# First half tiles of heads 1 and 2 among the first conditioning groups, in a decoder step on eight cores

## What was changed

The first halves (`c == 0`) of the tiles `ka`, `va`, `kr`, `vr` of heads 1 and 2, eight halves in all, move between half groups of `ada` 6, 3 and 7. They accumulate in a turn bank, ScalarE copies each to a `part` buffer, and once the second half is accumulated VectorE adds the two into the tile. The row groups between the tiles are dealt out anew (`FILL_OF`). In memory the halves of heads 0, 1 and 2 are regrouped: first halves of heads 1 and 2 share one load of 8 KB rows, while those of head 0 and the second halves of heads 1 and 2 lie as blocks of 512 KB, two of which, of different tiles, fill a slot by two DMAs with rows of 4 KB.

```diff
+SOONER = 2
+FILL_OF = [0, 3, 4, 5, 4, 4, 4, 2]
...
     ada = [whole("ada", g) for g in range(24)]
     half = [[(name, 0, c, 1) for name in TILES] for c in range(2)]
-    units = [ada[0], ada[4], ada[1], ada[5], ada[2], *half[0][0:2], ada[6], *half[0][2:4], ada[3], ada[7], ada[8]]
-    units += half[1]
+    tiles = [[[(name, h, c, 1) for name in TILES] for c in range(2)] for h in range(H)]
+    halves = [[(*u[0:2], 4 * n, 4) for n in range(2)] for u in ada]
+    units = [ada[0], ada[4], ada[1], ada[5], ada[2]]
+    early = [tiles[0][0][0:2], tiles[0][0][2:4]]
+    early += [[tiles[h][0][n] for h in range(1, SOONER + 1)] for n in range(4)]
+    late = [*halves[6], *halves[3], *halves[7]]
+    for n, pair_of_tiles in enumerate(early):
+        units += [*pair_of_tiles, late[n]]
+    units += [*late[len(early):], ada[8], *tiles[0][1]]
...
     for h in range(1, H):
-        for n, name in enumerate(TILES):
-            between = fill.pop(0) if n < 3 or h <= 4 else None
-            units.append((name, h, 0, 1))
-            if between:
-                units.append((*between[0:2], 0, 4))
-            units.append((name, h, 1, 1))
-            if between:
-                units.append((*between[0:2], 4, 4))
+        of_head = tiles[h][1] if h <= SOONER else [tiles[h][c][n] for n in range(4) for c in range(2)]
+        between = [(*u[0:2], 4 * n, 4) for u in fill[:FILL_OF[h]] for n in range(2)]
+        fill = fill[FILL_OF[h]:]
+        for n, tile in enumerate(of_head):
+            first, end = (len(between) * m // len(of_head) for m in (n, n + 1))
+            units += [tile, *between[first:end]]
...
+def shares():
+    out = {}
+    for kind in TILES:
+        for c in range(2):
+            out[kind, 0, c] = ((0, 0), (0, 1)), False, c
+        for h in range(1, SOONER + 1):
+            for c in range(2):
+                out[kind, h, c] = tuple((g, c) for g in range(1, SOONER + 1)), c == 0, h - 1
+    return out
...
-                sp.dma_start(raw[SLOT[m]][:], a["w"][m, :, :]).then_inc(landed[SLOT[m]], 16)
+                for to, unit, row in LOADS[m]:
+                    if row is None:
+                        sp.dma_start(raw[SLOT[m]][:], a["w"][unit, :, :]).then_inc(landed[SLOT[m]], 16)
+                    else:
+                        half = a["w"][unit, row:row + HALF, :].rearrange("q (r c) -> (q r) c", r=2)
+                        sp.dma_start(raw[SLOT[m]][:, to:to + CH], half).then_inc(landed[SLOT[m]], 16)
...
+                elif what == "part":
+                    name, h = e[1:]
+                    chunk_used(act, first_chunk[name, h])
+                    copy(part[name, h][:], turned_bank((name, h))[:, 0:T], DH ** -0.5 if name == "kr" else 1.0
+                         ).then_inc(turn_is_read((name, h)), 1)
...
+                elif what == "tile" and e[1:] in PART_NO:
+                    name, h = e[1:]
+                    t, bank = tile[name][h % 2], tile_bank(name, h)[:, 0:T]
+                    chunk_used(dve, last_chunk[name, h])
...
+                        tt(t[:], bank, part[name, h][:], ALU.add).then_inc(part_added, 1)
...
+                    in_parts = 0 < index <= SOONER
+                    if in_parts and c == 0:
+                        before = TURN_NO[kind, index]
+                        if before >= 2:
+                            pe.wait_ge(turn_read[before % 2], before // 2)
+                        out = turned_bank((kind, index))[:, 0:T]
+                    else:
+                        out = tile_bank(kind, index)[:, 0:T]
```

More of the change, by code:

```diff
@@ L68 @@
 Y_DVE, Y_POOL, Y_ACT = slice(0, 7), slice(7, 11), slice(11, KD)
+SOONER = 2
+FILL_OF = [0, 3, 4, 5, 4, 4, 4, 2]
+TILES = ("ka", "va", "kr", "vr")
 def weave():
@@ L110 @@
 CHUNKS_OF = {"pa": 4, "pb": 4}
-TILES = ("ka", "va", "kr", "vr")
 KMAJOR = ("o", "down")
@@ L114 @@
 ORDER = weave()
+def shares():
[7 more added lines that the diff above has]
+    return out
+SHARES = shares()
 def first_uses():
@@ L121, in first_uses, with layout @@
         for c in range(first, first + count):
-            if (kind, index, c // 2, 1) not in out:
-                out.append((kind, index, c // 2, 1))
-    return out
-UNITS = first_uses()
+            unit = (kind, *SHARES[kind, index, c][0:2]) if (kind, index, c) in SHARES else (kind, index, c // 2)
+            if unit not in out:
+                out.append(unit)
+    return out
+UNIT_KEYS = first_uses()
+UNIT_AT = {u: m for m, u in enumerate(UNIT_KEYS)}
+def layout(unit):
+    kind, index, first = unit
+    if kind not in TILES or not isinstance(index, tuple):
+        return (kind, index, first, 1)
+    row, col = np.arange(P)[None, :, None], np.arange(CW)[None, None, :]
+    of = 0 * row + col // CH if first else row // HALF + 0 * col
+    head, c = (np.array([half[n] for half in index])[of] for n in range(2))
+    at = row if first else 2 * (row % HALF) + col // CH
+    return (kind, (head, 0, at, CH * c + col % CH), 0, 1)
+UNITS = [layout(u) for u in UNIT_KEYS]
 MOVED = ("c", "u_rows", "ln_c", "oa", "ob", "merged", "u2", "hidden")
 HEAD_JOBS = ["rows", "ret_scores", "scores", "ret_out", "probs_t", "attend"]
-HEAD_GAP = 5
+HEAD_GAP = [5] * H
 LAST_GAP = 2
@@ L184, in schedule @@
         if kind in TILES:
+            if first == 0 and 0 < index <= SOONER:
+                at(n + 1, "part", *unit)
             if first + count == 2:
@@ L195, in schedule @@
                     head_free = max(n + 2, head_free)
-                    gap = LAST_GAP if index == H - 1 else HEAD_GAP
+                    gap = LAST_GAP if index == H - 1 else HEAD_GAP[index]
                     for job in HEAD_JOBS:
@@ L236, with loads @@
 MERGE0 = next(e[1] for e in SCHEDULE if e[0] == "chunk" and e[2] == "pa")
-PAIR_AT = {u[:3]: m for m, u in enumerate(UNITS)}
-PAIR = [PAIR_AT[e[2], e[3], e[4] // 2] for e in SCHEDULE if e[0] == "chunk"]
-DONE = [max(n for n in range(CHUNKS) if PAIR[n] == m) for m in range(len(UNITS))]
+def loads():
+    out, of, half = [], [], []
+    open_load, at_once = {}, {}
+    for e in SCHEDULE:
+        if e[0] != "chunk":
+            continue
+        unit, rows_8k, part_no = e[2:], True, e[4] % 2
+        if unit in SHARES:
+            halves, rows_8k, part_no = SHARES[unit]
+            m = UNIT_AT[e[2], halves, rows_8k]
+        else:
+            m = UNIT_AT[e[2], e[3], e[4] // 2]
+        if rows_8k:
+            if m not in at_once:
+                at_once[m] = len(out)
+                out.append([(0, m, None)])
+            of.append(at_once[m])
+            half.append(part_no)
+        else:
+            c = e[4]
+            if c not in open_load:
+                open_load[c] = len(out)
+                out.append([])
+            load = open_load[c]
+            half.append(len(out[load]))
+            out[load].append((CH * len(out[load]), m, HALF * part_no))
+            of.append(load)
+            if len(out[load]) == 2:
+                del open_load[c]
+    return out, of, half
+LOADS, PAIR, HALF_OF = loads()
+BYTES = [1 << 20] * len(LOADS)
+DONE = [max(n for n in range(CHUNKS) if PAIR[n] == m) for m in range(len(LOADS))]
 GROWN = PAIR[MERGE0] + PAIRS
@@ L248, in slots @@
     holds = {}
-    for m in range(len(UNITS)):
+    for m in range(len(LOADS)):
         free = m if m < PAIRS else (PAIRS + m - GROWN if GROWN <= m < GROWN + MORE else None)
@@ L259 @@
 SLOT, LEAVES = slots()
-FILLS = [SLOT[:m].count(SLOT[m]) for m in range(len(UNITS))]
-CHUNK_OF = [e[4] for e in SCHEDULE if e[0] == "chunk"]
+LANDS = [16 * sum(len(LOADS[q]) for q in range(m + 1) if SLOT[q] == SLOT[m]) for m in range(len(LOADS))]
 WHOLE = [e[2] not in TILES for e in SCHEDULE if e[0] == "chunk"]
@@ L270 @@
 ROWS_NO = {e[1:]: k for k, e in enumerate(e for e in SCHEDULE if e[0] == "rows_of")}
-TURN_NO = {e[1:]: k for k, e in enumerate(e for e in SCHEDULE if e[0] == "turn")}
+TURN_NO = [e[1:] if e[0] == "turn" else e[2:4] for e in SCHEDULE
+           if e[0] == "turn" or (e[0] == "chunk" and e[2] in TILES and 0 < e[3] <= SOONER and e[4] == 0)]
+TURN_NO = {unit: k for k, unit in enumerate(TURN_NO)}
+TURNED_NO = {e[1:]: k for k, e in enumerate(e for e in SCHEDULE if e[0] == "turn")}
+ROWS_OF = {k: u for u, k in ROWS_NO.items()}
+PART_NO = {e[1:]: k for k, e in enumerate(e for e in SCHEDULE if e[0] == "tile" and 0 < e[2] <= SOONER)}
 GROUP_NO = {u[:2]: k for k, u in enumerate(u for u in ORDER if u[0] not in TILES + KMAJOR and u[2] == 0)}
@@ L282 @@
               "key_bias": "key_bias", "variance": "variance"}
+LAST_READ_BY = {"ka": "scores", "va": "kr_rows", "kr": "ret_scores", "vr": "ret_scores"}
 A_NO = {(WORK_A_JOB[e[0]], e[1]): k for k, e in enumerate(e for e in SCHEDULE if e[0] in WORK_A_JOB)}
@@ L358, in build @@
     q_fox = place("q_fox", [P, H, R])
+    g_ret_at = top[0]
     g_ret = place("g_ret", [P, H, R])
@@ L361, in build @@
     g_exp = place("g_exp", [P, H, R])
+    sig_at = top[0]
     sig_a = place("sig_a", [P, KD, R])
@@ L378, in build @@
```

(79 more changed lines are left out.)

## The program it belongs to

```python
mod = jax.nn.silu(cond) @ w_ada + b_ada            # 2048 x 12288 weights
sh1, sc1, g1, sh2, sc2, g2 = jnp.split(mod, 6, axis=-1)
u = x * (1 + sc1) + sh1
proj = u @ w_in      # columns qa, ka, va, fa, qr, kr, vr, gr, ga, gb
oa = forgetting_attention(qa, ka, va, logf, past)  # 8 heads of 128
orr, ret_new = retention(rope(qr), rope(kr), vr, ret_state)
merged = sigmoid(ga) * (oa @ w_pa) + sigmoid(gb) * (ob @ w_pb)
x = LN(ALPHA * x + g1 * (merged @ w_o))
a, b = split((x * (1 + sc2) + sh2) @ w_up)
x = LN(ALPHA * x + g2 * ((gelu(causal_dwconv3(a)) * b) @ w_down))
```

## Baseline

| what | value |
|---|---|
| time, median of 3 runs | 1135.14 us (1133.66 to 1173.54) |
| profiled execution, its own time | 1134.33 us |
| span of the slowest core, all cores | 1132.4 us, 1121.0 to 1132.4 us |
| TensorE busy | 897.3 us (79%) |
| VectorE, ScalarE, GpSimd busy | 189.1, 184.1, 132.6 us |
| DMA moved | 373.85 MB, mean 330 GB/s |
| chain that ended last | DMA 57%, TensorE 41% |
| weight loads | 348 of 1024 KB, 11.9 us from issue to landing |

### Profiler output for the unedited kernel

How to read it: one execution, slowest core, us unless ns; L and a number is a source line. 1 busy time by engine, 2 the same in 40 slices (tenths; PEclk the granted TensorE clock), 3 DMA queues, 4 the chain that set the end, 5 groups by cost and what they waited for, 6 DMA issues and landing times.

```text
span 1132.4 us, 12477 instructions; the slowest of 8 cores (1121.0 to 1132.4 us)
## 1 busy us (share of the span) xinstructions
PE 897.3 (79%) x5014; PEld 433.9 (38%) x5014; DVE 189.1 (17%) x379; ACT 184.1 (16%) x365; POOL 132.6 (12%) x339
## 2 busy tenths in 40 slices
PE   4456689999999999999998867666666667766765
PEld 0015175665656666667653322222122112211222
DVE  0001033222233222222223202100000000000003
ACT  0001032322222222223222001100000000000002
POOL 3110230201001010101023000210111001110110
PEclk9977789999999999999999999999999999999998
DMA  9999999999999999999999999999999999999995
GB/s 281 327 343 344 329 338 304 304 327 314 322 339 328 342 333 337 347 325 339 329 344 339 339 345 343 335 343 343 339 343 346 327 342 345 335 343 337 315 347 201
DMA packets 54257, 373.85 MB, mean 330 GB/s; under 512 B 6546, under 2 KB 8254, under 8 KB 9528
## 3 DMA queue, kind: packets, MB, share of 16 engines
q1 hardware_dynamic: 52680, 369.95, 96.5%
q0 software_dynamic: 1088, 2.89, 0.9%
q10 hardware_dynamic: 432, 0.22, 0.1%
HBM read 371.19 MB, written 1.84 MB: 329 GB/s over the span
## 4 chain that ended last, share of the span: by engine, by line
DMA 57%; PE 41%; DVE 1%; ACT 1%; issue 1%; SPq 0%; ACTq 0%; DVEq 0%
DMA raw<-in_w 57%; PE bank L1268 38%; PE bank L1418 2%; PE bank L1274 1%; DVE w_lo L1013 0%; PE bank L1510 0%; ACT w_hi L836 0%; DVE r L1013 0%; ACT k_swap L836 0%; SPq L604 0%; ACT row_buf L836 0%; SPq L603 0%; DVE rstd L1013 0%; DVE mu_sq L1013 0%; SPq L606 0%
## 5 line engine op out<-in xcount | busy, mean ns | idle before, releaser
L1268 PE MATMUL bank<-raw,rows 128*64 128x512 f32 x1152 | 280.2, 605 | 85.8 <-DMA raw<-in_w 84.9
L1268 PE MATMUL bank<-raw,c_silu_of 128*32 128x512 f32 x768 | 140.3, 710 | 55.4 <-DMA raw<-in_w 52.0
L1268 PE MATMUL bank<-u_lo,w_hi 128*128 128x266 f32 x512 | 155.6, 304 | 12.8 <-DVE w_lo L1013 12.8
L1268 PEld LDWEIGHTS bank<-raw,rows 128*64 128x64 f32 x1152 | 71.4, 136 | 239.2 <-DMA raw<-in_w 110.1
L1268 PE MATMUL bank<-u_hi,w_hi 128*128 128x266 f32 x512 | 149.8, 293 | 0.0
L1268 PE MATMUL bank<-u_hi,w_lo 128*128 128x266 f32 x512 | 149.8, 293 | 0.0
L836 ACT ACTIVATE row_buf<-bank 128x512 f32<-128x512 f32 (+1 forms) x77 | 45.3, 590 | 484.8 <-PE bank L1268 484.8
L1268 PEld LDWEIGHTS bank<-u_lo,w_hi 128*128 128x128 f32 x512 | 100.3, 196 | 58.8 <-issue 57.1
L1268 PE MATMUL bank<-raw,hidden 128*64 128x512 f32 x352 | 87.6, 615 | 42.7 <-DMA raw<-in_w 42.6
L1013 DVE TENSOR_TENSOR w_lo<-raw,w_hi 128x1024 fp32r<-128x1024 f32 x64 | 81.7, 1282 | 223.3 <-ACT w_hi L836 223.3
L1069 DVE TENSOR_REDUCE added<-bank 128x168 f32<-128x336 f32 x41 | 20.8, 507 | 482.7 <-PE bank L1418 482.7
(11 more groups left out here) (256 smaller groups left out, 521.6 us busy)
## 6 DMA issues: line engine op xcount, KB each, us to landing
raw<-in_w SPq DMA_DIRECT2D x348, 1024.0 KB, 11.9
x<-in_x SPq DMA_DIRECT2D x1, 2128.0 KB, 21.8
consts<-in_consts SPq DMA_DIRECT2D x1, 656.0 KB, 11.8
state<-in_state POOLq DMA_DIRECT2D x1, 512.0 KB, 12.0
out_ret_prompt<-state_p SPq DMA_DIRECT2D x1, 512.0 KB, 9.8
out_ret_sample<-state SPq DMA_DIRECT2D x1, 512.0 KB, 10.4
out_kv_new<-kv_own SPq DMA_DIRECT2D x1, 336.0 KB, 7.9
consts<-in_consts SPq DMA_DIRECT2D x1, 282.0 KB, 14.2
```

The source lines that it names most:

```text
L1268: return nc.tensor.matmul(out, lhsT, rhs, start=start, stop=stop, skip_group_check=True)
```

## Measured

Faster: a run takes 0.84% less time than it did.

| what | before | after |
|---|---|---|
| time, median | 1135.47 us (1133.66 to 1180.25, 5 runs) | 1125.56 us (1123.70 to 1127.68, 5 runs) |
| profiled execution, its own time | 1134.33 us | 1125.56 us |
| span of the slowest core | 1132.4 us | 1123.8 us |
| TensorE busy | 897.3 us | 888.4 us |
| DMA moved, mean rate | 373.85 MB, 330 GB/s | 373.85 MB, 333 GB/s |

The ratio is 0.9916 with a 95% interval of 0.9900 to 0.9931: 9.6 us faster, 0.8%.

A forecast was written before the change was run, and what follows sets the result against it. The prediction took the weight stream to bound 90 to 150 us and TensorE about 170 to 300 us. Regaining 9.7 us less about 2 us gave 8 us, so 1135 becomes 1127 us, range 1117 to 1139.

The forecast's parts named there:

- What bounded the old place: From about 170 to 300 us TensorE is busy without a gap; loads wait for slots, holding the stream to 263, 315, 319 GB/s.
- What bounded the early stretch: From 90 to 150 us the weight stream bounds the kernel, at 338 and 333 GB/s, with 19 us of TensorE idle.
- What could be regained: Behind about 170 us, against 338 GB/s, the stream falls 3.3 MB short: 9.7 us to regain.
- What the new place costs: In the early stretch, about 2 us for 5 us of extra TensorE work and conditioning groups ending two loads later.
- named the clock: In the early stretch, a busier TensorE should be granted a higher clock, shrinking the work already there; no size given.
- Behind 300 us: Later heads keep their work near the balance of both limits; what was lost there comes back only in small part.
- The way to a slower kernel: Early-stretch clock stays low, eight halves take 48 us against 19 idle, stream stalls 29 us: 1164 us; slower-by-over-2% chance 0.05.
- ScalarE and VectorE don't matter: The added ScalarE copies and VectorE adds run on engines under a third busy; no time was counted for them.

## Looking back

### Why the prediction was right

The forecast was 1127 us, 8 us less than before, by moving TensorE work from a stretch where it was full to one where it was idle. Measured were 1125.6 us, 9.6 us less. The main cause: from about 170 to 300 us the weight stream had been held back by slots that TensorE freed too late, and eight half tiles, about 24 us of TensorE time, left it. The wait of the weight queue for slots from 150 to 300 us fell from 129.5 to 27.2 us, the rate from 240 to 300 us rose from 319 to 343 GB/s (in the slowest core of each kernel), and by 300 us the cores were on average 3.2 MB, 9.4 us, further on. The forecast's range, 1117 to 1139 us, held no change as well, so the time alone was a weak test; the runs below test the steps.

- What bounded the old place. Predicted: TensorE, by way of the slots. Right. With 21 of the 24 matmuls of each of the eight chunks left out where they stood, and nothing else changed, the kernel took 0.992 (0.987 to 0.997) of its time. With the new layout of the loads alone it took 1147.2 us (one time) where the kernel before began at 1146.7 us, and the rate stayed at 308 and 316 GB/s from 180 to 300 us. So the work is the main cause. With the old dealing of the row groups and all else as in the changed kernel it took 0.995 (0.992 to 0.997) of its time and moved 2.0 MB more from 180 to 300 us than with the layout alone, so the dealing is not the main cause either; whether it adds something is open.
- What bounded the early stretch. Predicted: the stream alone. Not quite. From 85 to 150 us the weight queue of the kernel before waited 21.6 us for slots. With the new layout alone, as in the changed kernel, that wait was about 1 us or less: the loads of head 0 no longer keep an unused half in a slot. That fits the 0.5 MB, 1.5 us, by which the cores of the changed kernel were ahead at 150 us, which the forecast did not have; no time shows this share by itself.
- What could be regained. Predicted: 9.7 us, the bytes missing behind 170 us. The eight cores gained 2.8 MB on average from 170 to 300 us, 8.2 us at 341 GB/s, and 0.4 MB, 1.2 us, before (55.6 against 55.2 MB at 170 us): 9.4 us. That the total came so near is in part luck: behind 170 us less was regained than predicted, and the early share made it up. The top rate taken, 338 GB/s, was low by 3.
- What the new place costs. Predicted: about 2 us, as 24 us of work meet 19 us of idle time. This term was too large, and its reason was wrong. With the same matmuls left out in the new place the kernel took 1126.95 us, with them 1128.1 us: about 1 us, within the spread of either. Two things made room. The moved loads bring stream time of their own: from head 0's first tile matmul to its second halves the stretch grew from 59.2 to 69.1 us, and it is 69.4 us with the moved matmuls left out, so the room was 19 + 10 us. And the mean granted clock there rose from 0.75 with the matmuls left out to 0.92 with them (medians of eight cores), so that putting 20.7 us of matmuls back raised TensorE's busy time from 45.7 to 57.2 us only. The prediction named the clock but gave it no number, and counted the later end of the conditioning groups as a cost only, not as room.
- The Trainium skill, "TensorE: Matmul & The Clock Gate", section "What you observe", shows back-to-back matmuls running at about half their speed at first and almost twice as fast once the engine has been kept busy. The trace agrees: in head 0's first tile chunk, after 4 us without a matmul, the matmuls start 0.22 us apart at first and 0.12 us apart later in the same chunk, in the kernel before and in the changed one.
- Behind 300 us. Predicted: little comes back. Right in sum, 3.2 MB ahead at 300 us and 3.3 MB at 900 us, but it hides two movements: 1.1 MB won until 540 us and 1.0 MB, 3 us, lost from 540 to 600 us. There TensorE waited 2.8 us for a split that stood behind a softmax on ScalarE, and the stream fell to 306 and 313 GB/s in the last head, which holds two row groups in place of three. With the old dealing of groups the two rates were 332 and 327 GB/s.
- The way to a slower kernel that was named, a clock that stays low in the new place and a stream that stalls for 29 us, did not come: the clock was 0.96 from 90 to 150 us.
- Predicted: ScalarE and VectorE don't matter, being under a third busy. That held for the sum, but in the dip their order decides when a split is ready: TensorE's 2.8 us of waiting ended with VectorE's half of it.

### What to carry to other kernels

Where a stream through a ring of slots is the limit on average, count for each stretch the bytes it moves below its top rate: that bounds what work taken out of the stretch can give back. Work that moves together with its loads brings their stream time into the new place, so count that as room beside the idle time (here 10 us beside 19), and where TensorE's clock is low between gaps, added work costs less busy time than its own length (here 11.5 us for 20.7). Look at the queue's waits and not only at TensorE's busy share: before, slots held the queue up for 21.6 us in a stretch where TensorE was a third idle; after, for 27.2 us in place of 129.5 from 150 to 300 us, where TensorE was still busy 95% of the time. Half of such a move may bring nothing: with only head 1 moved the kernel took 0.9985 of its time, and the 1.3 MB by which it was ahead at 270 us had shrunk to 0.3 MB at 400 us; that a late split caused this is read from the chain and not shown. Watch the end of the dealt sequence too, where the last head is left with fewer row groups between its tiles.

### What the runs showed of the hardware

- The top rate of the stream differed between the three chips: about 342, 335 to 337 and 340 GB/s from 700 to 1000 us (means of eight cores) for variants of this kernel. The Trainium skill, "Perfetto Trace Analysis", section "Engine Utilization", gives 358 GB/s per core as 100% of memory bandwidth; these runs stayed at 94 to 96% of it with the DMA share at 1.00.
- Whether loads of two DMAs with rows of 4 KB cost anything is open. The changed kernel issues three of them from 143 to 151 us (core 3); from 143 to 165 us it moved 330 GB/s, and 331 in its run on the third chip, where the kernel before moved 337 (means of eight cores, one execution each).
- 20.7 us of matmuls at full clock, put among gaps, raised TensorE's busy time by 11.5 us, with the mean granted clock up from 0.75 to 0.92: the work already there took less time at the higher clock.
